# A gated recurrence's scaled keys on VectorE instead of GpSimd, inside a three-block transformer kernel

## The chip, the cores and the metric

The kernel runs on one core of one Trainium2 chip. The metric is the device time of the whole program in microseconds (us). The names of the engines are those of the profile: PE is TensorE (its weight loads are PEld), DVE is VectorE, ACT is ScalarE, POOL is GpSimd, SP is SyncE, whose queue (SPq) issues most DMAs.

## The reference, cut to what matters

Two layers of a first block (a mixer, then a feed-forward part) are followed by one layer of a second block with routed experts. The change lies in the first block's mixer, in one of its three parts, a bidirectional gated recurrence in chunks:

```
def hgrn2_chunk_scan(q, k, v, log_f):      # q, k, log_f: (B, H, S, dk), H = 4 heads x 2 directions
    def step(state, inp):
        b = jnp.cumsum(gc, axis=-2)
        inter = jnp.einsum('bhtk,bhkv->bhtv', qc * jnp.exp(b), state)
        diff = b[..., :, None, :] - b[..., None, :, :]
        pair = jnp.where(tri, jnp.exp(jnp.where(tri, diff, 0.0)), 0.0)
        scores = jnp.einsum('bhtk,bhsk,bhtsk->bhts', qc, kc, pair)
        intra = jnp.einsum('bhts,bhsv->bhtv', scores, vc)
...
```

The beside-lying parts are a Fourier mixer and an attention with rotary embedding. All of it is float32. There are 512 positions, and the recurrence has width 256.

## The kernel before, in words

**The recurrence's levels.** The kernel uses chunks of 128 positions. `scores` holds a decay exp(b_t - b_s) in each pair, which isn't a plain product. So the kernel splits the pairs of a chunk into seven levels l = 0..6: at level l, blocks of 2^l positions stand beside each other in pairs, and the sum in the exponent is split at the middle of the pair. For each level, DVE subtracts the cumulated logarithms from the middle (`apart(l)`, four instructions, two for each direction `dr`), ACT takes the exponential (two instructions of 128x1024, one per direction, in place in `E8`), then queries times exponential (`queries(l)`, DVE, two instructions of 128x512, into `Q8`) and keys times exponential (two instructions of 128x512, into `K8`, on GpSimd in `rec_pool`). PE multiplies the two (scores, 16 matmuls of 64 rows by 128x128, for each half `hp` of the heads) into one of three PSUM banks, and DVE copies them under a mask into the score table (`pred`, COPY_PREDICATED, two instructions per `hp`; at l = -1 a product with the identity; at l = 6 ACT copies blocks).

**The projection beside it.** On PE the recurrence is woven with the projection x @ w_in by a fixed string of steps (`MIX_PE` for PE, `MIX` for the others: "c" is a step of the recurrence, "u" one of the projection and of what follows it). Each engine has one order, written out by hand; nothing is scheduled at run time but the waits on semaphores. The projection is computed as three float32r products, high x high, low x high and high x low. Each weight chunk of 1 MB comes by DMA (`raw`), and is split in two units of 128x1024: ACT writes the high part (`WH<-raw`), and DVE subtracts it to get the low part (`WL<-raw,WH`, `dve_lo`). A unit then feeds 24 matmuls on 512 columns (or 48 on 256 columns) on PE, 12 or 24 of them in a step, and PE waits for its low part (`w_lo`). The buffers hold three units.

**What DVE does in a step.** In `rec_dve` the second step of a level (`hp` = 1) is: two `pred`, then `queries(l + 1)`. The first step of the next level begins with `apart(l + 2)`. Projection steps stand between them, and the split of a unit is the first or second thing in them.

**The rotary part on GpSimd.** `rot_pool(i)` multiplies one of eight 128x512 tiles of queries and keys of the attention with the cosine (`turn[0]`, made on DVE in `rot_angles` just ahead of `apart(5)`). Its instructions read `A_mix<-A_mix 128x512` too. It also waits for copies of the tile made by DMA (`sw0`, `sw1`). On GpSimd products 0 and 1 stand behind the keys of level 5, and product 2 behind the keys of level 6.

Both layers run the same program for this stage, at 55 to 175 us and at 705 to 825 us of the profiled execution.

Of the kernel before, what the change touches and what calls it, by code (L numbers as in the profile page):

```python
# [14 lines left out]
ADD, SUB, MUL, MAX, MIN = ALU.add, ALU.subtract, ALU.mult, ALU.max, ALU.min  # L15
# [205 lines left out]
def build(nc, I, out):  # L221
    ctx = ExitStack()
    with ctx:
# [683 lines left out]
        def rec_pe(e, x):  # L907
            ly = x.ly
            turn = Turn(REC, f"rec{ly}")

            def bank():
                e.wait_ge(*freed(turn))
                return turn.next()[1]

            yield
            for l in range(-1, 7):
                for hp in range(2):
                    if l >= 0:
                        e.wait_ge(*at("rec_pool", ly, "k", l))
                        e.wait_ge(*at("rec_dve", ly, "q", l))  # L920
                        K8, Q8 = x.K8[l % 2], x.Q8[l % 2]
                    else:
                        e.wait_ge(*at("rec_dve", ly, "ks"))
                        e.wait_ge(*at("lin_dve", "out", x.head[2].n, 1))
                        K8, Q8 = x.K8[1], x.q8
                    bs = [bank(), bank()]
                    for ch in range(4):
                        for hh in range(2):
                            lo, g = 64 * hh, hp * 4 + ch
                            t = e.mm(bs[hh][:, ch * 128:(ch + 1) * 128], K8[lo:lo + 64, g, :], Q8[lo:lo + 64, g, :])  # L930
                            if ch == 3:
                                t.then_inc(*did("rec_pe", ly, "s", l, hp, hh))
                    yield
            yield
            for dr in range(2):
                e.wait_ge(*at("rec_dve", ly, "kl", dr))
                for hp in range(2):
                    b = bank()
                    for ch in range(4):
                        t = e.tr(b[:, ch * 128:(ch + 1) * 128], x.kl[dr][:, (hp * 4 + ch) * 128:(hp * 4 + ch + 1) * 128], ident)  # L940
                    t.then_inc(*did("rec_pe", ly, "kt", dr, hp))
            yield
            e.wait_ge(*at("lin_act", "ps", x.head[4].n, 1))
            for dr in range(2):
                for hp in range(2):
                    e.wait_ge(*at("rec_act", ly, "kt", dr, hp))
                b = bank()
                for ch in ORDER[dr][:3]:
                    for h in range(4):
                        hp, lo = h // 2, 64 * (h % 2)  # L950
                        t = e.mm(b[lo:lo + 64, (ch * 2 + hp) * 64:(ch * 2 + hp + 1) * 64],
                                 x.Kt[dr][:, (ch * 2 + hp) * 128 + lo:(ch * 2 + hp) * 128 + lo + 64],
                                 x.ai3[:, ch, h * 64:(h + 1) * 64])
                t.then_inc(*did("rec_pe", ly, "st", dr))
            yield
            for hp in range(2):
                for hh in range(2):
                    e.wait_ge(*at("rec_act", ly, "block", hp, hh))
            for dr in range(2):
                e.wait_ge(*at("rec_dve", ly, "qe", dr))  # L960
                e.wait_ge(*at("rec_dve", ly, "st", dr))
            for hp in range(2):
                b = bank()
                for ch in range(4):
                    cs, into = slice(ch * 128, (ch + 1) * 128), [dr for dr in range(2) if ch != ORDER[dr][0]]
                    for hh in range(2):
                        h, lo = hp * 2 + hh, 64 * hh
                        e.mm(b[lo:lo + 64, cs], x.ai3[:, ch, h * 64:(h + 1) * 64],
                             x.Sc[:, place(h) * S + ch * 128:place(h) * S + (ch + 1) * 128], True, False)
                    for dr in into:  # L970
                        for hh in range(2):
                            lo = 64 * hh
                            t = e.mm(b[lo:lo + 64, cs], x.St4[dr][lo:lo + 64, ch, hp, :],
                                     x.E8[dr][lo:lo + 64, hp * 4 + ch, :], False, dr == into[-1])
                t.then_inc(*did("rec_pe", ly, "o", hp))
            yield
            b = bank()
            for hp in range(2):
                e.wait_ge(*at("rec_act", ly, "sq", hp))
                t = e.mm(b[32 * hp:32 * hp + 32, :], c("ones64")[:, 48:80], x.E[:, hp * S:(hp + 1) * S])  # L980
            t.then_inc(*did("rec_pe", ly, "sum"))
            yield
            e.wait_ge(*at("rec_dve", ly, "ri"))
            for hp in range(2):
                b = bank()
                e.mm(b, c("hexp")[32 * hp:32 * hp + 32, :], x.E[32 * hp:32 * hp + 32, 0:S]).then_inc(
                    *did("rec_pe", ly, "ri", hp))
            yield
# [7 lines left out]
        def rec_act(e, x):  # L996
            ly = x.ly
# [5 lines left out]
            for l in range(-1, 7):  # L1003
                for hp in range(2):
                    if hp == 0 and l < 6:
                        for dr in range(2):
                            e.wait_ge(*at("rec_dve", ly, "e", l + 1, dr))
                            e.act(x.Ed[dr], x.Ed[dr], ACT.Exp).then_inc(*did("rec_act", ly, "e", l + 1, dr))
                    elif l == 6 and hp:
                        e.wait_ge(*at("rec_dve", ly, "te"))  # L1010
                        e.act(x.Ed[0], x.Ed[0], ACT.Exp).then_inc(*did("rec_act", ly, "te", 0))
                        e.wait_ge(*at("rec_pool", ly, "k", 6))
                        e.act(x.E8[1], shifted(x, 1), ACT.Exp).then_inc(*did("rec_act", ly, "te", 1))
                        e.act(x.dec, x.B3[:, :, 128:129].squeeze(2), ACT.Exp).then_inc(*did("rec_act", ly, "dec"))
                    for hh in range(2):
                        n, b = turn.next()
                        if l == 6:
                            o, i = t3(x.Sc[:, (hh * 2 + hp) * S:(hh * 2 + hp + 1) * S], 4), t3(b, 4)
                            e.wait_ge(*at("rec_pe", ly, "s", l, hp, hh))
                            e.wait_ge(*at("rec_dve", ly, "p", 5, hp, hh))  # L1020
                            e.act(o[0:64, :, 64:128], i[0:64, :, 64:128], ACT.Copy)
                            e.act(o[64:128, :, 0:64], i[64:128, :, 0:64], ACT.Copy).then_inc(*read("rec_act", turn, n))
                            mark("rec_act", ly, "block", hp, hh)
                    yield
# [35 lines left out]
        def rec_pool(e, x):  # L1060
            ly = x.ly
            if ly:
                e.wait_ge(*at("nrm_act", 2 * ly - 1, "root"))
            e.fill(x.B3[:, :, 0:1], 0.0).then_inc(*did("rec_pool", ly, "edge"))
            yield
            for l in range(-1, 7):
                if l < 6:
                    if l >= 0:
                        e.wait_ge(*at("rec_pe", ly, "s", l - 1, 1, 1))
                    for dr in range(2):  # L1070
                        e.wait_ge(*at("rec_act", ly, "e", l + 1, dr))
                        t = e.tt(halves(x.K8[(l + 1) % 2], l + 1, dr == 1), halves(x.E8[dr], l + 1, dr == 1),
                                 halves(x.k8[dr], l + 1, dr == 1), MUL)
                    t.then_inc(*did("rec_pool", ly, "k", l + 1))
                yield
                yield
            for _ in range(6):
                yield

        def rec_dve(e, x):  # L1080
            ly = x.ly
# [11 lines left out]
            def apart(l):  # L1093

                w = 2 ** l
                if l:
                    e.wait_ge(*at("rec_pool", ly, "k", l - 1))
                    e.wait_ge(*at("rec_dve", ly, "q", l - 1))
                for dr in range(2):
                    Bd, sh = x.B3[:, dr * 8:dr * 8 + 8, :], 1 - dr  # L1100
# [6 lines left out]
            def queries(l):  # L1107
# [7 lines left out]
                    t = e.tt(halves(x.Q8[l % 2], l, dr == 0), halves(x.q8, l, dr == 0), halves(x.E8[dr], l, dr == 0), MUL)  # L1115
                t.then_inc(*did("rec_dve", ly, "q", l))

            def total(dr):
                return bcast(x.B3[:, dr * 8:dr * 8 + 8, 128:129].squeeze(2), 2, 128)

            for l in range(-1, 7):
                for hp in range(2):
                    if hp == 0 and l < 6:
                        apart(l + 1)
                    elif hp == 0:
                        e.wait_ge(*at("rec_pool", ly, "k", 6))
                        e.wait_ge(*at("rec_dve", ly, "q", 6))
                        e.tt(x.E8[0], total(0), shifted(x, 0), SUB).then_inc(*did("rec_dve", ly, "te"))
                    elif l == 6:
# [17 lines left out]
                            mark("rec_dve", ly, "p", l, hp, hh)  # L1147
                    if hp and l < 6:
                        queries(l + 1)
                    yield  # L1150

            yield
# [2169 lines left out]
```

## Time and profile before

| | |
|---|---|
| median of 3 runs | 2262.43 us (2251.66, 2262.43, 2262.8) |
| profiled execution | 2258.82 us, its span 2256.8 us |
| mean granted TensorE clock | 0.981 |
| PE busy | 2161.2 us (96%) |
| DVE busy | 1321.1 us (59%) |
| ACT busy | 955.7 us (42%) |
| POOL busy | 189.6 us (8%) |

The span is what the profiler saw between the first and the last instruction; the profiled execution took 2.0 us more. "Busy" counts a time in which at least one instruction of the engine ran. The median lies 3.6 us above the profiled execution.

### The profile page before, as it was taken

Reading aid. Unit: us, or ns where it says so; the run is one execution under the profiler, and the core shown is the slowest. Engines: PE = TensorE matmul, PEld = TensorE weight load, DVE = VectorE, ACT = ScalarE, POOL = GpSimd, SP = SyncE. Lnnn points to the kernel's source line nnn. Section 1 sums busy time; section 2 is a strip of 40 time slices with the busy share of each in tenths; the row PEclk is TensorE's granted clock in tenths of the full one; section 3 lists DMA queues with packets and bytes.
Section 4 is the critical chain, followed back from the end, with each engine's and each line's share of the span. In section 5 each row is a group of like instructions: output and inputs, shape, how many; then the busy total and the mean of one; then the engine's idle time right before and its main releaser. Section 6 shows DMA issues by size and latency. Waiting matters only on the chain.

```text
span 2256.8 us, 32933 instructions
## 1 busy us (share of the span) xinstructions
PE 2161.2 (96%) x13984; PEld 1685.7 (75%) x13984; DVE 1321.1 (59%) x1976; ACT 955.7 (42%) x1442; POOL 189.6 (8%) x159
## 2 busy tenths in 40 slices
PE   8998999999999998999999998998999998999997
PEld 6785688888888785788888885675888558777775
DVE  8775555335437756455245453856543444888887
ACT  5444633222334347432122332344221224888885
POOL 1220000000001310100000200000000001122220
PEclk9999999999999999999999999998999998999999
DMA  5221033322321231122222221212110334799985
GB/s 183 66 80 66 29 117 117 117 98 101 104 90 62 69 94 38 57 94 95 103 101 94 94 94 54 75 52 80 58 59 31 124 118 184 272 345 364 355 342 210
DMA packets 55000, 275.67 MB, mean 122 GB/s; under 512 B 13143, under 2 KB 13399, under 8 KB 26049
## 3 DMA queue, kind: packets, MB, share of 16 engines
q1 hardware_dynamic: 45344, 264.32, 32.5%
q0 software_dynamic: 8928, 8.33, 1.1%
q8 instruction: 112, 1.84, 0.3%
q10 hardware_dynamic: 576, 0.87, 0.1%
q14 instruction: 40, 0.32, 0.0%
HBM read 268.31 MB, written 29.36 MB: 132 GB/s over the span
## 4 chain that ended last, share of the span: by engine, by line
PE 85%; DVE 8%; ACT 4%; DMA 1%; issue 1%; SPq 0%; POOL 0%; DVEq 0%; POOLq 0%; ACTq 0%
PE psum L123 82%; PE psum L126 3%; DVE A_mix L136 2%; DVE WL L136 1%; ACT A_mix L130 1%; ACT A_mix L133 1%; DVE A_second L136 1%; DMA A_moe<-h_rows,A_moe 1%; DVE A_second L144 1%; ACT WH L130 1%; DVE A_mix L162 0%; DVE A_mix L156 0%; DMA A_mix<-A_mix 0%; DVE ring_moe L136 0%; SPq L168 0%
## 5 line engine op out<-in xcount | busy, mean ns | idle before, releaser
L136 DVE TENSOR_TENSOR WL<-raw,WH 128x1024 fp32r<-128x1024 f32 x236 | 297.7, 1263 | 365.0 <-ACT WH L130 364.8
L130 ACT ACTIVATE WH<-raw 128x1024 fp32r<-128x1024 f32 x236 | 247.9, 1055 | 362.6 <-PE psum L123 345.8
L123 PE MATMUL psum<-HH,WH 128*128 128x512 f32 x736 | 301.9, 410 | 27.1 <-DVE HL L144 10.0
L123 PE MATMUL psum<-R_op,WH 128*128 128x512 f32 x1024 | 315.9, 390 | 0.0
L123 PE MATMUL psum<-R_ffn,WH 128*128 128x512 f32 x1024 | 315.1, 389 | 0.0
L123 PE MATMUL psum<-HH,WL 128*128 128x512 f32 x736 | 290.0, 394 | 0.0
L123 PE MATMUL psum<-HL,WH 128*128 128x512 f32 x736 | 289.8, 394 | 0.0
L123 PEld LDWEIGHTS psum<-R_op,WH 128*128 128x128 f32 x1024 | 192.2, 188 | 40.7 <-issue 1.0
L123 PEld LDWEIGHTS psum<-R_ffn,WH 128*128 128x128 f32 x1024 | 192.2, 188 | 40.0
L123 PE MATMUL psum<-R_ffn,WL 128*128 128x512 f32 x512 | 199.2, 389 | 0.0
L123 PE MATMUL psum<-R_op,WL 128*128 128x512 f32 x512 | 199.2, 389 | 0.0
L123 PE MATMUL psum<-R_moe 128*128 128x512 f32 x800 | 195.0, 399 | 3.8 <-DVE R_moe L136 1.5
L123 PEld LDWEIGHTS psum<-HH,WH 128*128 128x128 f32 x736 | 140.0, 190 | 75.2 <-DVE WL L136 22.6
L123 PEld LDWEIGHTS psum<-R_moe 128*128 128x128 f32 x800 | 149.0, 190 | 37.0 <-issue 4.4
L123 PE MATMUL psum<-A_second 64*64 64x64 f32 (+4 forms) x3736 | 158.0, 236 | 7.6 <-ACT A_second L132 2.7
L123 PEld LDWEIGHTS psum<-HH,WL 128*128 128x128 f32 x736 | 139.8, 190 | 30.5
L123 PEld LDWEIGHTS psum<-HL,WH 128*128 128x128 f32 x736 | 140.4, 191 | 28.8 <-issue 1.9
L123 PEld LDWEIGHTS psum<-A_second 64*64 64x64 f32 (+3 forms) x3736 | 127.3, 139 | 37.9 <-issue 23.8
L136 DVE TENSOR_TENSOR R_moe<-ring_moe,R_moe 128x1024 fp32r<-128x1024 f32 x128 | 150.7, 1219 | 7.8 <-ACT R_moe L130 7.7
L123 PE MATMUL psum<-A_mix 128*64 128x128 f32 (+4 forms) x1408 | 131.1, 324 | 17.1 <-DVE small L162 7.8
L130 ACT ACTIVATE R_moe<-ring_moe 128x1024 fp32r<-128x1024 f32 x128 | 135.7, 1064 | 22.3 <-PE psum L123 13.9
L130 ACT ACTIVATE A_second<-psum 128x512 f32<-128x512 f32 (+3 forms) x101 | 48.1, 495 | 200.7 <-PE psum L123 187.0
(207 smaller groups left out, 3016.7 us busy)
## 6 DMA issues: line engine op xcount, KB each, us to landing
ring_moe<-in_w_gu SPq DMA_DIRECT2D x64, 1024.0 KB, 10.7
raw<-in_w_in SPq DMA_DIRECT2D x41, 1024.0 KB, 5.0
raw<-in_w_up SPq DMA_DIRECT2D x32, 1024.0 KB, 4.9
raw<-in_w_down SPq DMA_DIRECT2D x32, 1024.0 KB, 4.9
ring_moe<-in_w_dn SPq DMA_DIRECT2D x32, 1024.0 KB, 7.2
raw<-in_w_out SPq DMA_DIRECT2D x12, 1024.0 KB, 5.0
kept<-A_second SPq DMA_DIRECT2D x20, 256.0 KB, 2.8
A_mix<-A_mix SPq DMA_DIRECT2D x64, 64.0 KB, 2.0
```

Source lines behind the costliest of these rows:

```text
L123: return self.raw.matmul(o, l, r, start=start, stop=stop)
L126: return self.raw.matmul(o, i, ident, is_transpose=True, start=True, stop=True)
L130: return self.raw.activation(o, i, f, scale=scale)
L133: return self.raw.activation(o, i, f, scale=scale, bias=bias, accum_out=accum)
L136: return self.raw.tensor_tensor(o, a, b, op)
L144: return self.raw.scalar_tensor_tensor(o, a, s, b, op0, op1)
```

## The change

The two key products of each level leave GpSimd's program. A new function `keys(l)` in `rec_dve` issues them on DVE, right behind `queries(l)`. Whoever waited for `rec_pool`'s "k" (PE before the scores, DVE before it overwrites the exponentials, ACT before its last one) now waits for `rec_dve`'s.

```diff
@@ rec_pe
-                        e.wait_ge(*at("rec_pool", ly, "k", l))
+                        e.wait_ge(*at("rec_dve", ly, "k", l))
                         e.wait_ge(*at("rec_dve", ly, "q", l))
@@ rec_act
-                        e.wait_ge(*at("rec_pool", ly, "k", 6))
+                        e.wait_ge(*at("rec_dve", ly, "k", 6))
@@ rec_pool
             e.fill(x.B3[:, :, 0:1], 0.0).then_inc(*did("rec_pool", ly, "edge"))
             yield
-            for l in range(-1, 7):
-                if l < 6:
-                    if l >= 0:
-                        e.wait_ge(*at("rec_pe", ly, "s", l - 1, 1, 1))
-                    for dr in range(2):
-                        e.wait_ge(*at("rec_act", ly, "e", l + 1, dr))
-                        t = e.tt(halves(x.K8[(l + 1) % 2], l + 1, dr == 1), halves(x.E8[dr], l + 1, dr == 1),
-                                 halves(x.k8[dr], l + 1, dr == 1), MUL)
-                    t.then_inc(*did("rec_pool", ly, "k", l + 1))
-                yield
-                yield
-            for _ in range(6):
-                yield
@@ rec_dve
+            def keys(l):
+                if l >= 1:
+                    e.wait_ge(*at("rec_pe", ly, "s", l - 2, 1, 1))
+                for dr in range(2):
+                    e.wait_ge(*at("rec_act", ly, "e", l, dr))
+                    t = e.tt(halves(x.K8[l % 2], l, dr == 1), halves(x.E8[dr], l, dr == 1), halves(x.k8[dr], l, dr == 1), MUL)
+                t.then_inc(*did("rec_dve", ly, "k", l))
@@ rec_dve, the end of a step
                     if hp and l < 6:
                         queries(l + 1)
+                        keys(l + 1)
                     yield
```

The same two lines change in `apart` and ahead of the last exponent of `rec_dve`, where "k" of `rec_pool` becomes "k" of `rec_dve`.

The first place is DVE's order in layer 0 around levels 1 and 2. The rows with `psum` and `M` are `pred`; the group of two that becomes four is `queries` and now `keys`; the four behind a `WL` are `apart` of the next level.

```order
 L136 TENSOR_TENSOR WL<-raw,WH 128x1024
 L156 COPY_PREDICATED A_mix<-M,psum 128x512 x2
-L136 TENSOR_TENSOR A_mix<-A_mix 128x256x2 x2
+L136 TENSOR_TENSOR A_mix<-A_mix 128x256x2 x4
 L136 TENSOR_TENSOR WL<-raw,WH 128x1024
 L136 TENSOR_TENSOR A_mix<-A_mix 128x128x4 x4
 L156 COPY_PREDICATED A_mix<-M,psum 128x512 x4
-L136 TENSOR_TENSOR A_mix<-A_mix 128x128x4 x2
+L136 TENSOR_TENSOR A_mix<-A_mix 128x128x4 x4
 L136 TENSOR_TENSOR WL<-raw,WH 128x1024
```

Nothing changes its place on DVE, but two instructions per level now stand between the queries and the split `WL` of the next unit.

The second place is GpSimd in layer 0, from the fill of the table's edge on: first as it was. The two rows with `s_rot_dve,s_sw0` and `s_sw1` are the first two rotary products, the ones that wait for `s_rec_act` are keys of levels 4, 5 and 6.

```order
L136 TENSOR_TENSOR A_mix0<-A_mix0 128x32x16 [waits s_rec_act,s_rec_pe]
L136 TENSOR_TENSOR A_mix0<-A_mix0 128x32x16 [waits s_rec_act]
L136 TENSOR_TENSOR A_mix0<-A_mix0 128x16x32 [waits s_rec_act,s_rec_pe]
L136 TENSOR_TENSOR A_mix0<-A_mix0 128x16x32 [waits s_rec_act]
L136 TENSOR_TENSOR A_mix0<-A_mix0 128x512 [waits s_rot_dve,s_sw0,s_lin_act]
L136 TENSOR_TENSOR A_mix0<-A_mix0 128x512 [waits s_sw1,s_lin_act]
L136 TENSOR_TENSOR A_mix0<-A_mix0 128x8x64 [waits s_rec_act,s_rec_pe]
```

And this is what stands there now:

```order
L136 TENSOR_TENSOR RS<-RS,A_mix0 128x512 [waits s_nrm_pool,s_nrm_act] x4
L165 MEMSET A_mix0 128x16
L136 TENSOR_TENSOR A_mix0<-A_mix0 128x512 [waits s_rot_dve,s_sw0,s_lin_act]
L136 TENSOR_TENSOR A_mix0<-A_mix0 128x512 [waits s_sw1,s_lin_act]
L136 TENSOR_TENSOR A_mix0<-A_mix0 128x512 [waits s_sw0,s_lin_act]
```

The first two rotary products no longer stand behind the keys of level 5; what they wait for is now only their own inputs.

## Rows read from the trace of the kernel before

**Rows 1.** The page: PE's busy time; the chain that ended last, by engine.
```profile
PE 2161.2 (96%) x13984; PEld 1685.7 (75%) x13984; DVE 1321.1 (59%) x1976; ACT 955.7 (42%) x1442; POOL 189.6 (8%) x159
PE 85%; DVE 8%; ACT 4%; DMA 1%; issue 1%; SPq 0%; POOL 0%; DVEq 0%; POOLq 0%; ACTq 0%
```

**Rows 2.** The chain that ended last, within 55:175: start us, us, what.
```profile
89.25 1.33 DVE A_mix L156 x2
90.58 1.17 DVE A_mix L136 x2
91.75 1.15 DVE WL L136
...
92.94 18.99 PE psum L123 x124
```

**Rows 3.** PE's waits in 60:145: total us, times, longest; in 710:795 it's the same row.
```profile
PE psum L123 <- DVE WL L136: 5.2, 6, 1.3
```

**Rows 4.** Timeline of PE: start, us, instruction [idle before it <- releaser].
```profile
68.61 0.39 PE L123 MATMUL psum<-WH,HH 128*128 128x256 f32 x1 [0.64 <-DVE WL L136]
78.33 0.50 PE L123 MATMUL psum<-HH,WH 128*128 128x512 f32 x1 [1.34 <-DVE WL L136]
92.94 0.50 PE L123 MATMUL psum<-HH,WH 128*128 128x512 f32 x1 [0.79 <-DVE WL L136]
...
107.78 0.50 PE L123 MATMUL psum<-HH,WH 128*128 128x512 f32 x1
...
115.63 0.50 PE L123 MATMUL psum<-HH,WH 128*128 128x512 f32 x1 [0.80 <-DVE WL L136]
124.24 0.50 PE L123 MATMUL psum<-HH,WH 128*128 128x512 f32 x1 [0.46 <-DVE WL L136]
139.22 0.39 PE L123 MATMUL psum<-WH,HH 128*128 128x256 f32 x1 [1.17 <-DVE WL L136]
```

**Rows 5.** Timeline of DVE, with POOL's keys of level 2.
```profile
90.48 1.27 DVE L136 TENSOR_TENSOR A_mix<-A_mix 128x512 f32<-128x512 f32 x2
91.67 1.22 DVE L136 TENSOR_TENSOR WL<-raw,WH 128x1024 fp32r<-128x1024 f32 x1
...
103.56 1.22 DVE L136 TENSOR_TENSOR WL<-raw,WH 128x1024 fp32r<-128x1024 f32 x1
...
84.30 2.52 POOL L136 TENSOR_TENSOR A_mix<-A_mix 128x512 f32<-128x512 f32 x2 [10.23 <-ACT A_mix L130]
```

**Rows 6.** Timelines of DVE, POOL, ACT and SP around levels 5 and 6.
```profile
116.75 2.50 DVE L136 TENSOR_TENSOR A_mix<-A_mix 128x512 f32<-128x512 f32 x4
...
122.30 1.88 DVE L136 TENSOR_TENSOR WL<-raw,WH 128x1024 fp32r<-128x1024 f32 x1 [1.16 <-ACT WH L130]
124.11 1.78 DVE L136 TENSOR_TENSOR A_mix<-A_mix 128x512 f32<-128x512 f32 x1
...
136.40 1.63 DVE L136 TENSOR_TENSOR A_mix<-A_mix 128x512 f32<-128x512 f32 x2
...
121.81 3.53 POOL L136 TENSOR_TENSOR A_mix<-A_mix 128x512 f32<-128x512 f32 x2
...
118.08 2.27 ACT L130 ACTIVATE A_mix<-A_mix 128x1024 f32<-128x1024 f32 x2 [8.85 <-DVE A_mix L136]
...
100.03 5.04 SPq L168 DMA_DIRECT2D A_mix<-A_mix  x8
```

**Rows 7.** PE's idle times elsewhere, in its timeline.
```profile
1416.66 0.50 PE L123 MATMUL psum<-HH,WH 128*128 128x512 f32 x1 [1.92 <-DVE WL L136]
...
262.74 0.44 PE L126 MATMUL psum<-C,branch_gates 128*128 128x128 f32 x2 [1.55 <-ACT A_mix L130]
...
223.93 1.13 PE L123 MATMUL psum<-A_mix 64*128 64x512 f32 x4 [2.72 <-DVE small L162]
```

**Rows 8.** Windows: length, PE busy (x), PEld, DVE, ACT, POOL, granted clock, DMA share, GB/s.
```profile
1417.25:1420.60 3.35, 3.35 (x9) 2.63 (x8) 3.31 (x6) 1.05 (x1) 0.00 (x0) 0.50 0.99 355
300.00:303.35 3.35, 3.35 (x17) 2.77 (x16) 2.10 (x3) 1.88 (x4) 1.83 (x2) 1.00 0.70 296
258.00:265.00 7.00, 5.06 (x54) 3.57 (x50) 3.90 (x13) 4.89 (x11) 0.00 (x0) 1.00 0.01 2
219.00:226.00 7.00, 3.99 (x35) 2.59 (x34) 5.49 (x13) 4.87 (x10) 0.00 (x0) 1.00 0.34 97
```

More of the change, by code:

```diff
@@ L1096, in apart @@
                 if l:
-                    e.wait_ge(*at("rec_pool", ly, "k", l - 1))
+                    e.wait_ge(*at("rec_dve", ly, "k", l - 1))
                     e.wait_ge(*at("rec_dve", ly, "q", l - 1))
@@ L1125, in rec_dve @@
                     elif hp == 0:
-                        e.wait_ge(*at("rec_pool", ly, "k", 6))
+                        e.wait_ge(*at("rec_dve", ly, "k", 6))
                         e.wait_ge(*at("rec_dve", ly, "q", 6))
```

## The prediction

> **What bounds the kernel now.** I read the page first: PE is busy for 96% of the span and holds 85% of the chain that ended last [rows 1]. So the change can only matter where PE stands still, and each such place has to be found. The chain within the stage of the recurrence [rows 2] shows what such a place is made of: the two masked copies of a level's last scores (89.25), the two query products (90.58), the split of the next weight unit (91.75), and then PE again at 92.94. PE's waits say how often that happens: in layer 0 six times, 5.2 us in all, always for DVE's `WL`, and in layer 1 the same six times and 5.2 us [rows 3]. PE's timeline names the six: idle times of 0.64, 1.34, 0.79, 0.80, 0.46 and 1.17 us, ending at 68.61, 78.33, 92.94, 115.63, 124.24 and 139.22 [rows 4]. GpSimd's keys are in none of them: the keys of level 2 start at 84.30 and take 2.52 us for two [rows 5], long before PE's scores of that level, which come behind the unit that starts at 92.94.
>
> **The cost of a key product on DVE.** The key products are new to DVE, but have the shape of the queries beside them. The two query products of level 2 start at 90.48 and the split behind them at 91.67 [rows 5], so a pair holds DVE for 1.19 us; I take 1.20. Fourteen pairs come to 16.8 us of DVE time. From below a pair could cost nothing only where something else is later; from above, 2.52 us, the pair's time on GpSimd, which I don't take since the shape has been timed on DVE itself.
>
> **Where it lies on the path.** The pair is put between queries and whatever follows. At levels 0, 2, 4 and 6 a `WL` follows for which PE already waits: the idle times of 0.64, 0.79, 0.80 and 1.17 us [rows 4]. Each becomes 1.2 us longer, since nothing in the chain copies, queries, split has slack. At levels 1, 3 and 5 the `WL` that follows is needed later: at level 3 it starts at 103.56, ends 1.22 later, and PE needs it at 107.78 [rows 4, 5]; 3.0 us of cover swallow 1.2. Were that cover gone, three more pairs per layer would cost 7.2 us in all. The idle time of 1.34 us at 78.33 is led by a `WL` that stands ahead of `keys(1)`, so it only moves. Without anything else: 4 x 1.2 = 4.8 us per layer.
>
> **What GpSimd does next.** With its keys gone, the rotary products 0 and 1 no longer stand behind the keys of level 5. Their copies were issued from 100.03 on [rows 6], so they will start as soon as DVE has written the cosine, right ahead of `apart(5)`, which starts at 116.75. That matters because the two engines block each other. GpSimd ran its two products from 121.81 in 3.53 us, and in that time DVE's `WL` at 122.30 took 1.88 us instead of the 1.22 at 91.67, and the 128x512 product at 124.11 took 1.78 us [rows 5, 6], against 0.6 for one of the pair at 90.48. Each GpSimd product holds the DVE instruction that overlaps it, in turn. The keys on GpSimd did not do that: they fell on masked copies from PSUM. In the changed kernel the two rotary products will be interleaved with `apart(5)`: two products of about 1.2 us each, so `apart(5)` ends about 2.4 us later than at present, and ACT's two exponentials (118.08) with it. Behind them on ACT stands the high part of the unit that PE waits for at 124.24: DVE's `WL` at 122.30 waited 1.16 us for it [rows 6]. It now comes 2.4 us later but runs undisturbed (1.22 instead of 1.88): PE's idle time of 0.46 grows by 2.4 - 0.7 = 1.7 us. Against that, the queries of level 6 at 136.40 took 1.63 us for two instead of 1.27, because rotary product 2 came out from behind the keys of level 6 just then [rows 6]; it will now run earlier, in the masked copies, so this place gains 0.4. Per layer 1.7 - 0.4 = 1.3 us. The bounds of this term: if nothing of the kind is felt (no lock on `apart`, none on the old places either), -0.5 - 0.4 = -0.9; if both old delays stay and the new one comes on top, 2.4.
>
> The Trainium skill has the rule ("SBUF — State Buffer", section "Who interferes with whom"): a VectorE instruction with two SBUF inputs and a GpSimd instruction that reads SBUF take one shared port for a whole instruction, and the second to issue waits. By that rule, `apart`, which reads two SBUF inputs, is held and the masked copies are not. The 1.88 and the 1.78 of this trace agree.
>
> **The sum of the waits.** 4.8 + 1.3 = 6.1 us per layer, 12.2 us for two.
>
> **TensorE's clock.** After the change ten idle times are about 2 us long: per layer 1.8 (0.64 + 1.2), 2.0, 2.0, 2.2 (0.46 + 1.7) and 2.0 (1.17 + 1.2 - 0.4). In the stage as it is, the longest single one up to 145 us is 1.34. Elsewhere in the trace an idle time of 1.55 us was not followed by a fall of the clock, with 1.00 granted over 258 to 265 [rows 7, 8]; one of 1.92 us, ending at 1416.66 between dense matmuls, was followed by a granted clock of 0.50 (1.2 GHz instead of 2.4) from 1417.25 to 1420.60; and one of 2.72 us, ending at 223.93, was not, with 1.00 over 219 to 226 [rows 7, 8]. So idle times of this length are in the region where it can go both ways, and I take half of the ten. The price of one comes from the two windows: 9 matmuls at 0.50, 17 at 1.00, in 3.35 us each; the work of the slow stretch would have taken 3.35 x 9 / 17 = 1.8 us, so it costs 1.6 us. Five of them: 8.0 us. Bounds: none, 0; all ten, 16.
>
> **The total.** 12.2 + 8.0 = 20.2 us. The profiled execution took 2258.8 us, so one like it would take 2279.0. The median of the runs shown is 3.6 us higher than that execution, and with it I'd come to 2282.6. I say 2280, between the two: 0.8 to 0.9% slower.
>
> **The rivals.**
> - *The clock stays up.* Only the waits count: 2258.8 + 12.2 = 2271. The 2.72 us that passed without a fall speaks for it, the 1.92 that did not speaks against. Chance 0.15.
> - *The clock falls nearly every time, or for longer stretches*: ten falls or more, 16 us at least: 2258.8 + 12.2 + 16 = 2287, up to 2295 where stretches are twice as long. Chance 0.13.
> - *GpSimd's early products do no harm to `apart(5)`*: then the second term is -0.9 per layer and the waits are 2 x (4.8 - 0.9) = 7.8; eight long idle times are left, with 4 x 1.6 = 6.4 for the clock: 2273. For it speaks only that no `apart` has been seen beside a GpSimd instruction yet. Chance 0.10.
> - *The pairs vanish.* If the `WL` could be moved or the cover were larger than I read it: 2259, no change. PE's waits name `WL` each time, so little speaks for it. Chance 0.03.
> - *Faster.* The keys come sooner by 2.52 - 1.20 = 1.3 us per level, and if PE's scores waited for them, that would be gained at 7 levels in 2 layers: 18 us, 2241. It decides from the point at which PE waits for GpSimd's keys, and in [rows 3, 4] not one wait is for them; that is why it is small. Chance 0.04. The Trainium skill ("GPSIMD Engine Reference", section "Engine selection") puts elementwise work on a tile to VectorE, at about half of GpSimd's time for two inputs; 2.52 against 1.19 agrees, and taken as the whole story it gives this rival.
>
> My forecast has the remaining 0.55.
>
> **The numbers.** The range must hold the two clock cases and the harmless GpSimd: from 2268 (the waits of 7.8 to 12 with hardly a fall, on the lower base) to 2291 (all ten falls on the base of the median). A measurement of this kernel tells about 0.5%, some 11 us, from no change. Faster by more: 0.04, the last rival. Within it: 0.16, from the vanished pairs, most of the case in which the clock stays up, whose 12.2 us lie near 11.3, and a little of the harmless case. Slower: 0.80.
>
> **What would show each step.** PE's waits for `WL` in 60:145 should rise from 5.2 us to about 11.3, still six, the longest a little over 2. POOL's list should have the rotary products 0 and 1 just behind the cosine, before `apart(5)` ends, and `apart(5)` should take about 4.9 us instead of 2.50. The `WL` of level 5's unit should take 1.22 us. The granted clock should show 0.50 in some three to seven new stretches within 60 to 150 and 710 to 800. I am wrong if the idle times grow by much less than 1.2 us (some cover that I haven't seen), or if GpSimd's products wait for something that I haven't seen, or if the clock doesn't fall or falls far longer.

## The result, and the profile after

The changed kernel took 2269.68 us in the median of 10 runs (2263.1 to 2277.32); the kernel before took 2255.43 us in 10 runs (2248.96 to 2262.8). The ratio is 1.0062, with a 95% interval of 1.0045 to 1.0078: slower by 0.6%, or 14 us (10 to 18). Forecast were 0.8 to 0.9% and 2280 us. The median of the kernel before came out 7 us lower with ten runs than with the three that I had.

The profiled execution took 2272.43 us, 13.6 more than that of before. The page's first lines are these:

```profile
span 2270.6 us, 32893 instructions
...
PE 2167.2 (95%) x13984; PEld 1690.7 (74%) x13984; DVE 1332.3 (59%) x2004; ACT 953.1 (42%) x1442; POOL 155.3 (7%) x131
```

DVE has 28 instructions more, POOL 28 less, as the change says. DVE's busy time grew by 11.2 us, not by 28 x 0.6 = 16.8. Most of the difference lies in instructions that GpSimd had held up and no longer does: in layer 0 alone the split at level 5 fell from 1.88 to 1.22 us and the product behind it from 1.78 to 0.68 us. In the chain that ended last, the stretch that answers to [rows 2] now reads (start us, us, what):

```profile
90.69 1.33 DVE A_mix L156 x2
92.02 2.37 DVE A_mix L136 x4
94.39 1.14 DVE WL L136
...
95.58 6.59 PE psum L123 x31
```

Four products (2.37 us) stand where two (1.17 us) stood, and the split follows 1.2 us later. PE's idle times, to be laid beside [rows 4], are these (start, duration, instruction, idle time ahead of it):

```profile
70.02 0.39 PE L123 MATMUL psum<-WH,HH 128*128 128x256 f32 x1 [1.84 <-DVE WL L136]
79.73 0.50 PE L123 MATMUL psum<-HH,WH 128*128 128x512 f32 x1 [1.32 <-DVE WL L136]
95.58 0.50 PE L123 MATMUL psum<-HH,WH 128*128 128x512 f32 x1 [2.00 <-DVE WL L136]
...
121.06 0.50 PE L123 MATMUL psum<-HH,WH 128*128 128x512 f32 x1 [1.99 <-DVE WL L136]
144.97 0.39 PE L123 MATMUL psum<-WH,HH 128*128 128x256 f32 x1 [2.02 <-DVE WL L136]
```

These are levels 0, 2, 4 and 6 with 1.84, 2.00, 1.99 and 2.02 us, and the one that only moved, 1.32. The one of level 5, 0.46 us before, is gone. PE's waits for `WL` in 60:146:

```profile
PE psum L123 <- DVE WL L136: 9.2, 5, 2.0
```

They rose from 5.2 us [rows 3] to 9.2, with five where six had been. Layer 1 has the same five times, 9.2 us. That is 2 x 4.0 = 8.0 us; 0.4 us of it is given back in layer 0, where another idle time of 0.40 us, at 148.0, is gone too. So the waits make about 7.6 us.

The rest is the granted clock. A new stretch at half of it lies behind the idle time at 95.58 (window: length, PE busy, and so on, then the granted clock), and another like it in layer 1:

```profile
96.70:100.05 3.35, 3.35 (x9) 2.21 (x7) 1.23 (x3) 3.15 (x4) 0.00 (x0) 0.50 0.02 5
```

The 12 matmuls from 95.58 on took 4.6 us instead of the 3.0 of before: 1.6 us. Two such stretches in this execution give 3.2 us, and 7.6 + 3.2 = 10.8 of the 13.8 us by which the span grew. The remaining 3 us lie behind this stage, where the program is the same and the clock fell at other times than before.

### The profile page after: what moved, and what is told of

Read it like the earlier page. It is cut to its first block, busy times and chain, and to the rows that moved or that the text cites. A ratio compares the mean times of both kernels' runs of the same rounds, so it can differ in the third digit from the quotient of the medians.

```text
span 2270.6 us, 32893 instructions
## 1 busy us (share of the span) xinstructions
PE 2167.2 (95%) x13984; PEld 1690.7 (74%) x13984; DVE 1332.3 (59%) x2004; ACT 953.1 (42%) x1442; POOL 155.3 (7%) x131
## 3 DMA queue, kind: packets, MB, share of 16 engines
q8 instruction: 112, 1.84, 0.3%
## 4 chain that ended last, share of the span: by engine, by line
PE 86%; DVE 8%; ACT 4%; issue 1%; DMA 1%; SPq 0%; DVEq 0%; POOLq 0%; ACTq 0%
PE psum L123 83%; PE psum L126 3%; DVE A_mix L136 2%; DVE WL L136 1%; ACT A_mix L133 1%; ACT A_mix L130 1%; DVE A_second L136 1%; DVE A_second L144 1%; DVE A_mix L162 0%; ACT WH L130 0%; DMA A_mix<-A_mix 0%; SPq L168 0%; DVE A_mix L156 0%; DVE ring_moe L136 0%; DVE HL L136 0%
## 5 line engine op out<-in xcount | busy, mean ns | idle before, releaser
L136 DVE TENSOR_TENSOR A_mix<-A_mix 128x512 f32<-128x512 f32 (+2 forms) x178 | 126.8, 768 | 10.5 <-DMA A_mix<-A_mix 9.8
```

The source lines that it names most:

```text
L136: return self.raw.tensor_tensor(o, a, b, op)
```

## The experiments

Each ran beside executions of the kernel before on the same chip, and its ratio and interval are against those. I speak of idle times per layer; layer 1 repeats layer 0 within 0.1 us unless I say so.

### Keys on VectorE, but behind the split

The edit, cut, against the changed kernel:

```diff
                     if hp == 0 and l >= 0:
+                        keys(l)
                     if hp == 0 and l < 6:
                         apart(l + 1)
...
                     if hp and l < 6:
                         queries(l + 1)
-                        keys(l + 1)
```

> The keys stay on VectorE, but are issued at the start of the next step, behind the split of the weight unit, ahead of the next level's subtractions. Theory A (the change costs because the pair of products stands ahead of the split that TensorE waits for): the idle times at levels 0, 2, 4 and 6 return to 0.6, 0.8, 0.8 and 0.8 us; the one of level 5, where ScalarE's exponentials come 1.2 us later, grows to about 1.0. Total within 3 us of the kernel before. Rival B (the 17 us of additional VectorE work cost wherever they stand): 10 us or more above the kernel before, like the change.

Measured: 1.0029 (1.0012 to 1.0045) against before, 6.5 us (3 to 10). The idle times at levels 0, 2, 4 and 6 are 0.64, 0.79, 0.79 and 0.79 us: the place ahead of the split was what had lengthened them. But three new waits came up. PE's, DVE's and POOL's timelines:

```profile
116.16 0.50 PE L123 MATMUL psum<-HH,WH 128*128 128x512 f32 x1 [0.79 <-DVE WL L136]
120.79 0.38 PE L123 MATMUL psum<-A_mix 64*128 64x128 f32 x2 [1.61 <-DVE A_mix L136]
127.58 0.50 PE L123 MATMUL psum<-HH,WH 128*128 128x512 f32 x1 [1.59 <-DVE WL L136]
134.16 0.38 PE L123 MATMUL psum<-A_mix 64*128 64x128 f32 x2 [0.82 <-DVE A_mix L136]
...
117.29 5.97 DVE L136 TENSOR_TENSOR A_mix<-A_mix 128x512 f32<-128x512 f32 x6
...
116.88 3.31 POOL L136 TENSOR_TENSOR A_mix<-A_mix 128x512 f32<-128x512 f32 x2 [94.66 <-DVE A_mix L136]
```

PE's scores of level 4 waited 1.61 us for the late keys, the unit of level 5 1.59 us for the split behind ScalarE (I had expected about 1.0), and the scores of level 5 again 0.82 us for their keys. Ahead of the first two, two things came together: the pair of keys stood there, and GpSimd's rotary products took turns with it (six instructions in 5.97 us, where `apart(5)` alone had taken 2.50 for four). All idle times of both layers are 5.9 us more than before, without a fall of the clock in this stage. Theory A's total of within 3 us is missed, by the scores that I had not watched. Rival B, 10 us and more wherever the products stand, isn't excluded by the time: the interval reaches 10 us, and the two medians (2266.87 and 2256.63) lie 10.2 us apart. What speaks against it are the waits, which went from some places to others and add up to the 6.5 us.

### Only the odd levels on VectorE

The edit of `rec_dve`, cut, against the changed kernel:

```diff
                     if hp and l < 6:
                         queries(l + 1)
-                        keys(l + 1)
+                        if (l + 1) % 2:
+                            keys(l + 1)
```

(The even levels' keys are in GpSimd's program as before.)

> Only the keys of levels 1, 3 and 5 are made on VectorE, beside the queries as in the change; those of 0, 2, 4 and 6 are on GpSimd again. Theory A: the splits behind the odd levels have 3 us of cover, so no idle time of TensorE grows; 0 to -2 us against the kernel before, since the rotary products 0 and 1 again run early and leave the split of level 5 alone (0.46 us per layer). Rival B (work on VectorE costs in proportion): 3/7 of the change's 14 us, +6.

Measured: 1.0023 (1.0006 to 1.0041), 5 us (1 to 9). No idle time grew behind an odd level's pair: the cover at levels 1, 3 and 5 holds (the 1.93 us below stand ahead of level 5's pair). The even ones are 0.64, 0.79, 0.79, and 0.79 at level 6 (1.17 before). But at level 5 there is what my prediction had forecast for the changed kernel. DVE's, POOL's and PE's timelines:

```profile
115.59 0.74 DVE L144 SCALAR_TENSOR_TENSOR A_mix<-TAB,C,RS 128x512 f32<-128x512 f32 x1
116.25 4.67 DVE L136 TENSOR_TENSOR A_mix<-A_mix 128x512 f32<-128x512 f32 x4
...
115.84 3.33 POOL L136 TENSOR_TENSOR A_mix<-A_mix 128x512 f32<-128x512 f32 x2 [5.37 <-DVE A_mix L136]
...
125.24 0.50 PE L123 MATMUL psum<-HH,WH 128*128 128x512 f32 x1 [1.93 <-DVE WL L136]
```

`apart(5)` takes 4.67 us instead of 2.50 [rows 6], since GpSimd's two rotary products, now free of the keys of level 5, take turns with its first two instructions. The idle time behind it is 1.93 us instead of 0.46. So the term of the sum exists, and its size was right to 0.2 us; it just isn't in the changed kernel. The idle times of both layers are 1.7 us more than before. The clock fell behind the 1.93 us in both layers, which at 1.6 us each makes 3.2 us; together 4.9, the measured 5. The window behind it in layer 0 and in layer 1:

```profile
125.90:129.20 3.30, 3.30 (x9) 2.58 (x8) 3.30 (x6) 0.00 (x0) 0.00 (x0) 0.50 0.01 2
781.25:784.55 3.30, 3.30 (x9) 2.62 (x8) 3.30 (x7) 0.00 (x0) 0.00 (x0) 0.50 0.00 0
```

That theory A forecast a small gain here is a miss. Rival B's +6 fits the time as well; against it stands that no idle time came up behind the three pairs that are new on VectorE.

### Queries behind the split, keys on GpSimd

The edit, cut, against the kernel before:

```diff
                     if hp == 0 and l >= 0:
+                        queries(l)
                     if hp == 0 and l < 6:
                         apart(l + 1)
...
-                    if hp and l < 6:
-                        queries(l + 1)
```

> The kernel before (keys on GpSimd), with the queries also moved behind the split of the weight unit. Theory A: the split comes 1.2 us earlier wherever TensorE waits for it directly: 0.64, 0.79, 0.80 and most of 1.17 us per layer vanish, part of it comes back at level 5, where ScalarE is what is late: -4 to -6 us against the kernel before. Rival: the queries then run beside GpSimd's keys and the two hold each other up, 1.2 us per level: 0 or a loss.

Measured: 0.9970 (0.9952 to 0.9988), 7 us faster than before (3 to 11). The idle times of both layers are 3.1 us less. The waits at levels 0, 2 and 4 are gone. What is left is 1.36 at level 1, 1.73 at level 5 and 0.79 ahead of the scores of level 5, which PE's waits sum up as

```profile
PE psum L123 <- DVE WL L136: 3.1, 2, 1.7
PE psum L123 <- DVE A_mix L136: 0.8, 1, 0.8
```

The rival, that queries and GpSimd's keys hold each other up, is not in the trace to an extent that PE feels.

### Queries and keys behind the split

The same edit with `queries(l)` and `keys(l)`, on the changed kernel.

> Queries and keys both on VectorE, both behind the split. Theory A: the idle times of levels 0, 2, 4 vanish, that of level 5 grows to about 1.8 since the subtractions come 1.2 us later against TensorE and ScalarE's exponentials with them; no idle time over 1.9 us is left, so the granted clock falls no more often than before. -2 to -4 us against the kernel before. Rival B: about +10, as 17 us of VectorE work are still added.

Measured: 1.0039 (1.0023 to 1.0055), 9 us slower than before (5 to 12). A miss: I had expected a gain. PE's waits in layer 0:

```profile
PE psum L123 <- DVE A_mix L136: 3.9, 3, 2.7
PE psum L123 <- DVE WL L136: 3.6, 2, 2.0
```

The waits at levels 0, 2 and 4 did vanish, but others took their place: 2.01 us at level 1, 2.72 (PE's scores of level 4 for their keys), 1.60 at level 5, 0.84 and 0.35. Behind the split four products stand between PE and its scores, and the cover there does not carry that at every level; at level 4 GpSimd's rotary products took turns with them besides. I had also expected no idle time over 1.9 us and no further fall of the clock: behind the 2.01 us of level 1 it fell in both layers. Waits and falls make 4.5 + 3.2 = 7.7 us. The total is near rival B's +10, too, so the times alone don't tell the theories apart; the places of the waits do.

### The changed kernel again

> The changed kernel once more, in another execution. In its profile GpSimd's first rotary product waited 2.8 us for its data path while the four subtractions of level 5 ran at full speed; three other kernels (keys late, odd levels, both late) had GpSimd and VectorE take turns at the same spot with the same distance in time. If that is chance, some of the two layers should show turns this time; if it is fixed by the program, GpSimd waits again in both. The granted clock should fall behind another set of the eight idle times of 1.8 to 2.0 us, 0 to 8 of them, about half on average; the total 12 to 16 us above the kernel before.

Measured: 1.0053 (1.0032 to 1.0073). PE's idle times are 1.85, 1.32, 2.00, 1.99 and 2.02 us in layer 0: waits repeat to 0.01 us. In both layers GpSimd waited again. Its first product and DVE's subtractions:

```profile
121.44 5.32 POOL L136 TENSOR_TENSOR A_mix<-A_mix 128x512 f32<-128x512 f32 x2 [99.04 <-DVE A_mix L136]
...
121.86 2.49 DVE L136 TENSOR_TENSOR A_mix<-A_mix 128x512 f32<-128x512 f32 x4
```

5.32 us for two products, 2.49 us for the four subtractions: here VectorE lost nothing and GpSimd waited for all four. Four layers out of four went the same way, so it isn't chance. The clock fell behind 2 of the 8 idle times of 1.8 to 2.0 us, at 96.2 and 748.2. I had expected another set than the first time, about half of the eight; it was the same set, the two of level 2.

### The keys twice

```diff
                     e.wait_ge(*at("rec_act", ly, "e", l, dr))
+                    t = e.tt(halves(x.K8[l % 2], l, dr == 1), halves(x.E8[dr], l, dr == 1), halves(x.k8[dr], l, dr == 1), MUL)
+                t.then_inc(*did("rec_dve", ly, "k first", l))
+                e.wait_ge(*at("rec_dve", ly, "k first", l))
+                for dr in range(2):
                     t = e.tt(halves(x.K8[l % 2], l, dr == 1), halves(x.E8[dr], l, dr == 1), halves(x.k8[dr], l, dr == 1), MUL)
                 t.then_inc(*did("rec_dve", ly, "k", l))
```

> The changed kernel with every pair of key products made twice (the second pair waits for the first). Theory A: another 1.3 us at each of levels 0, 2, 4 and 6, so 4 x 1.3 x 2 = 10 us of waits more; the idle times are then 3.1 to 3.3 us, after which the clock should fall nearly every time, 8 x 1.6 us = 13 at least against about half of that in the changed kernel; at the odd levels the cover of 3 us holds. About 2270 + 10 + 6 = 2286 on the median. Rival (the clock has no part; waits alone): 2280. Rival B (all VectorE work costs): +18 us and more, 2288, with idle times at the odd levels too.

Measured: 1.0184 (1.0147 to 1.0220) in 5 runs, 41 us above the kernel before, median 2293.28. PE's timeline at levels 2, 4 and 5, and two windows:

```profile
98.84 0.79 PE L123 MATMUL psum<-HH,WH 128*128 128x512 f32 x1 [3.34 <-DVE WL L136]
125.38 0.65 PE L123 MATMUL psum<-HH,WH 128*128 128x512 f32 x1 [3.33 <-DVE WL L136]
146.43 0.38 PE L123 MATMUL psum<-A_mix 64*128 64x128 f32 x2 [1.17 <-DVE A_mix L156]
```

```profile
98.35:101.65 3.30, 2.81 (x7) 2.23 (x8) 2.84 (x5) 1.48 (x2) 0.00 (x0) 0.50 0.00 0
125.65:128.95 3.30, 3.30 (x9) 2.52 (x9) 3.30 (x4) 0.00 (x0) 2.85 (x2) 0.50 0.73 251
```

Each second pair adds 1.3 us at levels 0, 2, 4 and 6, as theory A says. The clock fell behind seven of the eight idle times of 3.2 to 3.4 us, against 2 of 8 at 1.8 to 2.0. That the total is 7 us above my 2286 has its place too: at level 5 the cover is used up, PE's scores waited 1.17 us (1.18 in layer 1), and in this kernel GpSimd did take turns with `apart(5)` in both layers (0.37 us of idle time at level 5 in layer 0, 1.97 in layer 1). Those make 4.7 us. DVE's and POOL's timelines in layer 0:

```profile
126.51 4.66 DVE L136 TENSOR_TENSOR A_mix<-A_mix 128x512 f32<-128x512 f32 x4
...
126.10 3.31 POOL L136 TENSOR_TENSOR A_mix<-A_mix 128x512 f32<-128x512 f32 x2 [103.92 <-DVE A_mix L136]
```

### Waits ahead of level 5's subtractions

Two kernels, each the changed one with waits that have long been satisfied: ahead of each of the four subtractions of level 5, and ahead of the first alone.

```diff
                     if l == 5:
+                        e.raw.wait_ge(*at("rec_act", ly, "ln"))
+                        e.raw.wait_ge(*at("rec_dve", ly, "scan"))
                     e.tt(halves(x.E8[dr], l, False), mid, halves(Bd, l, False, sh), SUB)
...
```

This is the edit of the first kernel, cut: the same three lines stand ahead of the second subtraction of each direction. The second kernel has one wait, for `ln`, once ahead of all four.

> The changed kernel with two satisfied waits ahead of each of the four subtractions of level 5. If what kept GpSimd from the shared path was that VectorE's instructions stood back to back without a break, GpSimd and VectorE now take turns (each of the first two subtractions 1.75 us instead of 0.68), the idle time of TensorE at level 5 comes to about 2.0. If waits play no part, GpSimd waits 2.8 us as before and level 5 has no idle time.

> The changed kernel with one more satisfied wait ahead of the first subtraction of level 5 alone. If the one place that decides is the border between the rotary angles and the first subtraction, turns begin here already: 1.78 and 1.75 us for the first two. If it takes a break between all of them, nothing changes against the changed kernel.

Measured, one run each: 2271.01 and 2270.24 us. In both kernels and both layers GpSimd waited as in the changed kernel. With waits ahead of all four:

```profile
120.92 5.32 POOL L136 TENSOR_TENSOR A_mix<-A_mix 128x512 f32<-128x512 f32 x2 [98.73 <-DVE A_mix L136]
...
121.33 2.49 DVE L136 TENSOR_TENSOR A_mix<-A_mix 128x512 f32<-128x512 f32 x4
```

Satisfied waits on VectorE's instructions didn't change who got the path. The rest of what decides it was not tried.

### A version that beats both

```diff
-            steps[f"s{ROT - 1}"] = lambda: rot_angles(e, x)
+            steps[f"s{ROT - 3}"] = lambda: rot_angles(e, x)
```

on the kernel with the queries behind the split, and that kernel once more beside it.

> Keys on GpSimd as before, queries behind the split, and the two rotary angle products of VectorE (1.27 us, just ahead of the subtractions of level 5) moved to a place two units earlier where VectorE stood idle for 1.4 us. Theory A: at level 5 TensorE waits for ScalarE's copy, which waits for these subtractions, so the idle time of 1.73 us falls by 1.2 to about 0.5 in each layer: 2.4 us less than with the queries alone late, 7 to 9 us less than before. Rival (the other wait there, VectorE's split held up by GpSimd's rotary product, 0.66 us, decides): 1.73 us stays or falls by no more than 0.5.

> The same kernel as in the run with the queries late, in other executions beside the one above: 4 to 8 us below the kernel before; idle times of 1.36, 1.73 and 0.79 us as in the first profile, since waits repeat and only the granted clock differs.

Measured: 0.9958 (0.9937 to 0.9979) with the angles early, and 0.9977 (0.9962 to 0.9991) for the queries late alone, 5 us below the kernel before, with idle times of 1.35, 1.73 and 0.82 us, within 0.03 us of its first profile. The wait at level 5 is

```profile
121.36 0.50 PE L123 MATMUL psum<-HH,WH 128*128 128x512 f32 x1 [0.48 <-DVE WL L136]
```

0.48 us instead of 1.73, in both layers, as theory A said. PE's waits for `WL` in layer 0 are 1.8 us, where the kernel before has 5.2; the wait of level 5's scores for their queries (0.82 us) stays. This version is 9.5 us (5 to 14) faster than the kernel before. That it beats the one with the queries late by the expected 2.4 us is within both intervals, not shown by the times; the trace shows it.

## Where the prediction was right, and which step failed

**What bounds the kernel.** Right. The whole change lies in PE's waits for `WL` and the clock behind them. Moving the pair behind the split took the waits of levels 0, 2, 4 and 6 back to 0.6 to 0.8 us. All kernels can be laid side by side. The second column has the idle times of PE in this stage, both layers, up to the unit of level 6, less the 10.8 us of the kernel before; the third the stretches of 3.4 us at half the clock there, of which the kernel before has none (one twice as long counts as two); the fourth the sum, with 1.6 us for a stretch.

| kernel | waits, us | stretches | sum, us | measured, us |
|---|---|---|---|---|
| changed | 7.5 | 2 | 10.7 | 14 (10 to 18) |
| changed, again | 7.5 | 2 | 10.7 | 12 (7 to 17) |
| keys late | 5.9 | 0 | 5.9 | 6.5 (3 to 10) |
| odd levels | 1.7 | 2 | 4.9 | 5 (1 to 9) |
| queries and keys late | 4.5 | 2 | 7.7 | 9 (5 to 12) |
| keys twice | 22.9 | 9 | 37.3 | 41 (33 to 50) |
| queries late | -3.1 | 0 | -3.1 | -7 (-11 to -3) |
| queries late, again | -3.0 | 0 | -3.0 | -5 (-9 to -2) |
| queries late, angles early | -5.5 | 0 | -5.5 | -9.5 (-14 to -5) |

Each sum lies within the measured interval. The amount of work on VectorE alone (rival B) doesn't order these rows: the last three have the same VectorE work as the kernel before and are faster.

**The pair costs 1.20 us, at levels 0, 2, 4, not at 1, 3, 5.** Right: 0.64 to 1.84, 0.79 to 2.00, 0.80 to 1.99. The kernel with the odd levels alone shows the cover from the other side.

**GpSimd's early products, +1.3 us per layer.** This step failed. The sum had +1.7 at level 5 and -0.4 at level 6. The products did start right behind the cosine, at 121.78. But in the changed kernel they did not hold up `apart(5)`:

```profile
121.53 0.74 DVE L144 SCALAR_TENSOR_TENSOR A_mix<-TAB,C,RS 128x512 f32<-128x512 f32 x1
122.19 2.49 DVE L136 TENSOR_TENSOR A_mix<-A_mix 128x512 f32<-128x512 f32 x4
...
121.78 5.32 POOL L136 TENSOR_TENSOR A_mix<-A_mix 128x512 f32<-128x512 f32 x2 [99.51 <-DVE A_mix L136]
```

`apart(5)` took 2.49 us, and GpSimd was the one that waited. So level 5 gained its 0.46 us and level 6 its 0.35 (1.17 + 1.20 became 2.02): -0.8 per layer, in place of +1.3. That is the rival of the harmless products, to which I gave 0.10 with 7.8 us for the waits; 7.6 were measured. The mechanism as such exists: in four other kernels the engines took turns at that spot, right behind the cosine (1.77 to 1.79 us for the first instruction of DVE), in both layers each. With odd levels on VectorE and with the keys twice that instruction was a subtraction of `apart(5)`, as I had forecast; with the keys late and with queries and keys late it was one of the products that now stood ahead of it. I took for given that GpSimd gets the path at the next border between two VectorE instructions, as the 1.88 and 1.78 of the kernel before showed. The Trainium skill ("SBUF — State Buffer", section "Who interferes with whom") says that the port pair that VectorE and GpSimd share is an exclusive lock, and that the order of issue decides who blocks. The 1.78 us of VectorE and the long wait of GpSimd in these traces agree; who gets it next, where both wait, came out both ways in runs of this case.

**The clock, +8.0 us.** The mechanism was right and the size too large. I had ten idle times of about 2 us; there are eight, as level 5's is gone. I took half of them; in the two profiled executions of the changed kernel, and in the two with waits ahead of level 5, the clock fell behind 2 of 8 each time. The price of one, 1.6 us, was right, so the term measures 2 x 1.6 = 3.2 us in this stage. The mean granted clocks of the executions say something alike from another side: 0.9829 in 75 of the kernel before, 0.9811 in 22 of the changed one. As time at half clock that is 2 x (1 - 0.9829) x 2256 = 77 us and 2 x (1 - 0.9811) x 2268 = 86 us, 9 us more, and at 1.6 us for 3.4 some 4 us of cost. On the chip of the repetition alone it is 0.9841 and 0.9818, 11 us more and 5 us of cost. Not all of it need be in this stage.

My even chance was wrong in kind, too. The falls were not spread evenly over the idle times: in those four executions the clock fell behind 7 of the 8 of level 2 (2.00 us), 1 of the 8 of level 0 (1.84 to 1.85 us), and none of the 16 of levels 4 and 6 (1.99 to 2.02 us). So the place counts and not only the length; what makes the place is open.

**The sum.** Waits 7.6 and clock 3.2 to 5 make 11 to 13 us; measured were 14 (10 to 18) and, in the repetition, 12 (7 to 17). Forecast were 12.2 and 8.0. Both terms were too large, by 4.6 us and by 3 to 5, so they didn't make up for each other. The median of 2269.68 lies 10 us under my 2280: 6 us of it from the terms, 4 from the base, which came out at 2255.43 where I had 2259.8. It is inside the range only because the range reached down to 2268, and that bound was set for low waits with hardly a fall of the clock. The branch that came true is the rival of the harmless products, at 2273 and with a chance of 0.10, with 2 falls where it had 4; the forecast proper, with 0.55, did not. What was forecast rightly is the direction and its cause, the pairs ahead of four splits. That the time was slower had 0.80; with an interval of 0.45 to 0.78% in the first set and 0.3 to 0.7% in the second, it wasn't far from the 0.5% at which I had drawn that line.

## What to carry to other kernels

Ask of a product that moves to another engine what stands behind it in that engine's order, before asking how fast it is there: 1.2 us ahead of a split for which TensorE waits cost 1.2 us, and the same 1.2 us at a level with 3 us of cover cost nothing. Then count what is released on the engine that gets free; it may start early and meet an instruction that was alone before. Where TensorE already waits for a chain, put everything that doesn't belong to the chain behind it, and look at what each such product gives to others: queries could go behind the split, queries and keys together could not.

## What the runs showed of the hardware that I had not expected

GpSimd's instruction can be kept from its path by VectorE until four instructions in a row are through (4.06 us for one that takes 1.3 alone), or take turns with the same four instructions (the kernels with odd levels and with the keys twice). The distances in time agree within 0.01 us: it starts 0.25 to 0.26 us behind the rotary product of VectorE in all of them. Which of the two happens went with the program: 8 of 8 layers in four profiled executions of the changed kernel and its two variants with waits went one way, 8 of 8 in four other kernels (two of them with other products at the spot) the other. Satisfied waits ahead of VectorE's instructions made no difference. What it depends on stays open.

The length of an idle time of PE doesn't settle whether the clock falls behind it. Idle times up to 1.73 us were not followed by a fall in this stage in any of the runs. At 1.8 to 2.0 us 8 of 32 were in the changed kernel and its variants, nearly all at level 2. In other kernels both of 1.93 us (level 5, odd levels) and both of 2.01 us (level 1, queries and keys late) were followed by one, but not the one of 1.97 us (level 5, keys twice), and neither of the two of 2.7 us ahead of level 4's scores in the kernel with queries and keys late. From that kernel:

```profile
120.02 0.38 PE L123 MATMUL psum<-A_mix 64*128 64x128 f32 x2 [2.72 <-DVE A_mix L136]
...
77.80:81.10 3.30, 3.30 (x9) 2.54 (x8) 3.30 (x6) 0.63 (x1) 0.00 (x0) 0.50 0.19 30
...
120.02:123.42 3.40, 3.40 (x26) 2.90 (x27) 3.40 (x6) 1.95 (x2) 0.00 (x0) 1.00 0.02 5
```

At 3.2 to 3.4 us it was 7 of 8. Doubling the keys cost 41 us where the first pair cost 14 for two reasons: the waits grew by 15 us more, and there were nine stretches at half the clock in place of two, which is 11 us.
